# DeltaNet heads with unscaled keys, key lengths carried in per-head decay rows, TensorE's head loop written out, and side products dealt anew

**Profiler page.** How to read it: one execution, slowest core, us unless ns; L and a number is a source line. 1 busy time by engine, 2 the same in 40 slices (tenths; PEclk the granted TensorE clock), 3 DMA queues, 4 the chain that set the end, 5 groups by cost and what they waited for, 6 DMA issues and landing times.

```text
span 2501.6 us, 39690 instructions
## 1 busy us (share of the span) xinstructions
PE 2403.1 (96%) x14448; PEld 1731.6 (69%) x14448; DVE 1007.8 (40%) x2061; ACT 940.0 (38%) x2447; POOL 286.2 (11%) x193
## 2 busy tenths in 40 slices
PE   6989999999999999999999999959999999999998
PEld 3455656566665656565644444649999999999996
DVE  2547574756657574754524423740001000100013
ACT  3154555536464555535421123212222232223213
POOL 0012220302022221301100000000100110111000
PEclk8989999999999999999999999969999999999999
DMA  9521212010111212011333322347886888688864
GB/s 334 212 55 37 68 26 78 22 61 22 44 60 37 68 26 78 1 60 54 106 148 123 138 86 93 127 170 265 290 297 241 278 288 298 237 283 287 298 233 159
DMA packets 198455, 361.94 MB, mean 145 GB/s; under 512 B 8954, under 2 KB 72327, under 8 KB 195243
## 3 DMA queue, kind: packets, MB, share of 16 engines
q1 hardware_dynamic: 192139, 341.77, 39.1%
q0 software_dynamic: 6176, 18.29, 2.9%
HBM read 319.97 MB, written 40.06 MB: 144 GB/s over the span
## 4 chain that ended last, share of the span: by engine, by line
PE 93%; DVE 2%; DMA 2%; ACT 1%; issue 1%; SPq 0%; DVEq 0%; POOL 0%; ACTq 0%; POOLq 0%
PE bank L611 32%; PE bank L2134 20%; PE bank L2148 10%; PE bank L1763 5%; PE bank L1500 4%; PE bank L797 3%; PE bank L1518 2%; PE bank L789 2%; PE bank L866 1%; PE bank L855 1%; PE bank L871 1%; PE bank L782 1%; DMA arena<-in_ada_w 1%; PE bank L846 1%; PE bank L870 1%
## 5 line engine op out<-in xcount | busy, mean ns | idle before, releaser
L611 PE MATMUL bank<-arena 128*128 128x512 f32 (+1 forms) x2496 | 928.2, 497 | 15.2 <-DMA arena<-in_w_in 12.9
L2134 PE MATMUL bank<-arena 128*128 128x144 f32 x4096 | 513.0, 286 | 3.1 <-ACT arena L2182 3.1
L2134 PEld LDWEIGHTS bank<-arena 128*128 128x128 f32 x4096 | 509.7, 190 | 3.2 <-ACT arena L2182 3.2
L611 PEld LDWEIGHTS bank<-arena 128*128 128x128 f32 x2496 | 375.2, 192 | 170.6 <-issue 167.4
L2249 DVE TENSOR_TENSOR arena<-arena,bank 128x144 f32<-128x144 f32 x128 | 39.2, 306 | 700.1 <-ACT arena L2196 700.1
L2148 PE MATMUL bank<-arena 128*128 128x144 f32 x2048 | 257.3, 286 | 0.7 <-DVE arena L2249 0.7
L2148 PEld LDWEIGHTS bank<-arena 128*128 128x128 f32 x2048 | 253.8, 189 | 1.9 <-DVE arena L2249 0.9
L797 PEld LDWEIGHTS bank<-arena 128*128 128x128 f16 x1296 | 98.2, 98 | 169.4 <-issue 156.2
L971 ACT ACTIVATE arena<-bank 128x384 f16<-128x384 f16 (+1 forms) x360 | 160.2, 496 | 139.8 <-PE bank L797 101.8
L2196 ACT ACTIVATE arena<-bank 128x144 f32<-128x144 f32 x128 | 37.5, 293 | 464.2 <-PE bank L2134 464.2
L642 ACT ACTIVATE arena<-bank 128x512 f32<-128x512 f32 (+1 forms) x156 | 76.7, 492 | 252.4 <-PE bank L611 252.0
(11 more groups left out here) (296 smaller groups left out, 2733.7 us busy)
## 6 DMA issues: line engine op xcount, KB each, us to landing
arena<-in_exp_w_gate SPq DMA_DIRECT2D x32, 2048.0 KB, 10.1
arena<-in_exp_w_up SPq DMA_DIRECT2D x32, 2048.0 KB, 15.2
arena<-in_exp_w_down SPq DMA_DIRECT2D x32, 2048.0 KB, 10.9
arena<-in_w_in SPq DMA_DIRECT2D x52, 512.0 KB, 5.2
arena<-in_ada_w SPq DMA_DIRECT2D x24, 1024.0 KB, 7.9
side_dram<-arena SPq DMA_DIRECT2D x20, 576.0 KB, 3.3
arena<-g_dram SPq DMA_DIRECT2D x16, 576.0 KB, 5.0
arena<-in_x_sample SPq DMA_DIRECT2D x16, 512.0 KB, 7.4
```

The costliest lines, as they stand in the source:

```text
L611: ins = nc.tensor.matmul(unit_bank(order, name)[:, 0:n], w[:, k, :], hT3[:, k, at:at + n], start=(k == 0), stop=(k == KD - 1))
L2134: last = nc.tensor.matmul(banks[3 + f % 2][:, m * CAP:(m + 1) * CAP], w_unit[2 * half + m][:, k, col:col + P], xsT[:, k, :], start=(k == 0 ...
```

**Starting point.**

- median of 3 runs: 2503.26 us (2501.55 to 2506.3)
- the profiled execution: 2503.38 us, span 2501.6 us
- PE (TensorE) busy: 2403.1 us, 96% of the span
- DVE / ACT / POOL busy: 40% / 38% / 11%
- chain that ended last: PE 93%, DVE 2%, DMA 2%, ACT 1%
- the products with ones for the length of k (L760): first start 144.3 us, last 1129.3 us (once per head)
- ACT copy of 384 columns out of a bank (L971): mean 496 ns
- ACT copy of a unit out of a bank (L642): mean 492 ns
- DMA arena<-g_dram (576 KB, decay rows spread to 128 partitions): median 5.0 us from issue to landing
- DMA side_dram<-arena (576 KB): median 3.3 us from issue to landing

**Computes.**

```
q = l2norm(q) * (DN_HEAD_DIM ** -0.5)
k = l2norm(k)
...
g = jnp.cumsum(g, axis=-1)
decay = jnp.exp(jnp.where(incl, g[..., :, None] - g[..., None, :], -jnp.inf))
k_beta = k * beta[..., None]
lmat = jnp.where(strict, jnp.einsum('bhnck,bhnsk->bhncs', k_beta, k) * decay, 0.0)
a = lmat + jnp.eye(CHUNK, dtype=jnp.float32)
rhs = jnp.concatenate([v * beta[..., None], k_beta * jnp.exp(g)[..., None]], axis=-1)
sol = lax.linalg.triangular_solve(a, rhs, left_side=True, lower=True, unit_diagonal=True)
...
attn = jnp.einsum('bhnck,bhnsk->bhncs', q, k) * decay
...
# scan over chunks, once per direction
v_new = u_c - w_c @ S
o_c = q_c @ S + attn_c @ v_new
S = S * d_c + k_c.T @ v_new
...
o = o * lax.rsqrt(jnp.mean(o * o, axis=-1, keepdims=True) + EPS)
o = o * onorm_g * jax.nn.silu(gate)
```

**Patch.**

- k stays unscaled. Its nine columns of squared lengths come from ScalarE, out of the banks that hold the turned k (as q's did), and their logarithm is added to the columns of decay sums; the reciprocal lengths go into the factors `ndec` and `kd`, and the factor of q.
- The three products with `ones` per head go, with ScalarE's squares over kT, its Ln and Exp over 1152 columns, and VectorE's scaling of kT.
- The decay rows are no longer turned and stored once for all heads in the prologue. Each head turns 18 columns in three small transposes, VectorE copies them out, a DMA stores them, and two DMAs spread them over the partitions, after the store has landed. VectorE's decay arguments come after that.
- At the head's end the sum of both directions moves from GpSimd to VectorE, and the squares from GpSimd (and a VectorE reduction) to ScalarE.
- `FILLS` and `ORDER` deal the projection matmuls anew (the last looped place, `end2`, gets none), and TensorE's loop over the heads is written out.

```diff
-        g_dram = nc.dram_tensor("g_dram", (2 * H, T), F32).ap()
+        g_dram = nc.dram_tensor("g_dram", (H, 2 * T), F32).ap()
...
+        k_log, k_rec, q_arg = take(NT), take(NT), take(NT)
+        g_cols = take(2 * NT)
+        gcb_k, ndec_k, kd_k = [take(NT) for _ in range(2)], [take(NT) for _ in range(2)], [take(NT) for _ in range(2)]
+        g_rows = take(3 * P)
...
-        def pe_decay_rows(pe):
-            pe.wait_ge(*at_step("gc_ready"))
-            for t in range(NT):
-                last = nc.tensor.transpose(banks[2 + t // 3][0:2 * H, (t % 3) * P:(t % 3 + 1) * P], tab["gc"][:, t, :], ident)
-            last.then_inc(*reach("gT_filled"))
...
-            dve.wait_ge(*at_step("gT_filled"))
-            for b in range(3):
-                last = nc.vector.tensor_copy(gT_rows[0:2 * H, b * 384:(b + 1) * 384], banks[2 + b][0:2 * H, 0:384])
-            last.then_inc(*reach("gT_ready"))
...
-        USES = {0: ["qT", "kT", "kk"], 1: ["nk", "vT", "kq"]}
+        USES = {0: ["kT", "qT", "kk"], 1: ["gT", "vT", "kq"]}
...
-        ORDER = ("q1", "q0", "v0", "k0", "g0", "A0", "B0", "q2", "v1", "v2", "k1", "k2", "g1", "g2", "A1", "A2", "B1", "B2")
+        ORDER = ("q1", "q0", "v0", "k0", "g0", "q2", "A0", "B0", "v1", "v2", "k1", "k2", "g1", "g2", "A1", "A2", "B1", "B2")
...
-        FILLS = {"start": 6, "nk": 5, "qT": 16, "kk": 16, "Y20": 8, "Y21": 8, "Y22": 2, "X0": 1, "X1": 1, "X2": 1, "res": 2, "fix": 4, "end1": 6}
+        FILLS = {"start": 6, "kT": 10, "qT": 24, "kk": 16, "Y20": 4, "Y21": 7, "Y22": 2, "X0": 1, "X1": 1, "X2": 1, "res": 2, "fix": 4, "end1": 6}
...
+        def load_decays(sp, h):
+            all_drained(sp, h, 1, "gT")
+            sp.dma_start(g_dram[bass.ds(h, 1), :].rearrange("o (g r c) -> (o r) g c", g=3, r=6), g_rows[0:6, :].rearrange("p (g c) -> p g c", g=3)).then_inc(sem("g_saved"), 16)
+            sp.wait_ge(sem("g_saved"), 16 * h + 16)
             for d in range(2):
-                if what != "state":
-                    sp.dma_start(grow[d], g_dram[bass.ds(h + d * H, 1), :].to_broadcast([P, T])).then_inc(sem(f"head_in{d}"), 16)
-                if what != "decay":
-                    sp.dma_start(S[d][1], (a["state_dn_fwd"], a["state_dn_bwd"])[d].rearrange("b l h k v -> (b l h k) v")[bass.ds(h * P, P), :]).then_inc(sem(f"head_in{d}"), 16)
+                sp.dma_start(grow[d], g_dram[bass.ds(h, 1), d * T:(d + 1) * T].to_broadcast([P, T])).then_inc(sem(f"head_in{d}"), 16)
...
             def head(h):
+                load_decays(sp, h)
...
+            def turn_tokens(d, name, src):
+                for g in range(3):
+                    if name != "kT":
+                        drained(pe, h, d, name, g)
+                    for i in range(3):
+                        last = nc.tensor.transpose(TRI[d][g][:, i * P:(i + 1) * P], src[:, tcol(3 * g + i):tcol(3 * g + i) + P], ident)
+                    last.then_inc(sem(f"filled{d}"), 1)
             fill("start")
             pe.wait_ge(sem("scan_done"), h + 1)
-            pe.wait_ge(sem("sq_ready"), h + 1)
-            for b, (at, n) in enumerate(SPAN):
-                nc.tensor.matmul(TRI[1][b][:, 0:n], ones, k_square[:, at:at + n], start=True, stop=True).then_inc(sem("filled1"), 1)
-            fill("nk")
+            pe.wait_ge(sem("qk_silu"), 2 * h + 1)
+            turn_tokens(0, "kT", kT)
+            fill("kT")
             pe.wait_ge(sem("qk_silu"), 2 * h + 2)
+            turn_tokens(0, "qT", qT)
+            pe.wait_ge(sem("columns"), 5 * h + 2)
             for g in range(3):
-                for i in range(3):
-                    last = nc.tensor.transpose(TRI[0][g][:, i * P:(i + 1) * P], qT[:, tcol(3 * g + i):tcol(3 * g + i) + P], ident)
-                last.then_inc(sem("filled0"), 1)
+                nc.tensor.transpose(TRI[1][g][0:6, 0:P], g_cols[:, 6 * g:6 * g + 6], ident).then_inc(sem("filled1"), 1)
             fill("qT")
-            for d, name in ((0, "kT"), (1, "vT")):
-                pe.wait_ge(sem("k_normed" if d == 0 else "v_ready"), h + 1)
-                for g in range(3):
-                    drained(pe, h, d, name, g)
-                    for i in range(3):
-                        last = nc.tensor.transpose(TRI[d][g][:, i * P:(i + 1) * P], (kT, vT)[d][:, tcol(3 * g + i):tcol(3 * g + i) + P], ident)
-                    last.then_inc(sem(f"filled{d}"), 1)
+            pe.wait_ge(sem("v_ready"), h + 1)
+            turn_tokens(1, "vT", vT)
...
-                if j == 1:
-                    act.wait_ge(sem("qk_silu"), 2 * h + 1)
-                    nc.scalar.activation(k_square[:, 0:CTX], kT[:, 0:CTX], ACT.Square)
-                    nc.scalar.activation(k_square[:, CTX:T], kT[:, LAT0:LAT0 + LAT], ACT.Square).then_inc(sem("sq_ready"), 1)
...
-            for b, (at, n) in enumerate(SPAN):
-                filled(act, h, 1, "nk", b)
-                nc.scalar.activation(k_square[:, at:at + n], TRI[1][b][:, 0:n], ACT.Ln, bias=eps_c).then_inc(sem("drained1_act"), 1)
-            all_drained(act, h, 1, "nk")
-            nc.scalar.activation(k_square, k_square, ACT.Exp, scale=-0.5).then_inc(sem("rnorm"), 1)
-            evac("nk")
-            for g in range(3):
-                filled(act, h, 0, "qT", g)
-                for i in range(3):
-                    t = 3 * g + i
-                    last = nc.scalar.activation(kq_flat[0][:, t * P:(t + 1) * P], TRI[0][g][:, i * P:(i + 1) * P], ACT.Square, accum_out=q_norm[:, t:t + 1])
-                last.then_inc(sem("drained0_act"), 1)
-            all_drained(act, h, 0, "qT")
-            nc.scalar.activation(q_norm, q_norm, ACT.Ln, bias=eps_c).then_inc(sem("q_ln"), 1)
-            act.wait_ge(sem("q_ln"), h + 1)
-            nc.scalar.activation(q_norm, q_norm, ACT.Exp, scale=-0.5, bias=qscale_c)
+            def squares(name, junk, sums, kept=None):
+                for g in range(3):
+                    filled(act, h, 0, name, g)
+                    for i in range(3):
+                        t = 3 * g + i
+                        last = nc.scalar.activation(junk[:, t * P:(t + 1) * P], TRI[0][g][:, i * P:(i + 1) * P], ACT.Square, accum_out=sums[:, t:t + 1])
+                    if kept is not None:
+                        last = nc.scalar.activation(flat(kept, g), TRI[0][g][:, 0:384], ACT.Copy)
+                    last.then_inc(sem("drained0_act"), 1)
+                all_drained(act, h, 0, name)
+            squares("kT", dm_flat[1], k_rec, ktok)
+            nc.scalar.activation(k_log, k_rec, ACT.Ln, bias=eps_c).then_inc(sem("lengths"), 1)
+            act.wait_ge(sem("lengths"), 3 * h + 1)
+            nc.scalar.activation(k_rec, k_log, ACT.Exp, scale=-0.5).then_inc(sem("lengths"), 1)
+            evac("kT")
+            squares("qT", kq_flat[0], q_norm)
+            nc.scalar.activation(q_norm, q_norm, ACT.Ln, bias=eps_c).then_inc(sem("lengths"), 1)
             evac("qT")
-            for g in range(3):
-                filled(act, h, 0, "kT", g)
-                nc.scalar.activation(flat(ktok, g), TRI[0][g][:, 0:384], ACT.Copy).then_inc(sem("drained0_act"), 1)
 
             for d in range(2):
                 act.wait_ge(sem("gdiff"), 2 * h + d + 1)
                 nc.scalar.activation(dm_flat[d], dm_flat[d], ACT.Exp).then_inc(sem("decay_exp"), 1)
+            act.wait_ge(sem("columns"), 5 * h + 5)
+            nc.scalar.activation(q_norm, q_arg, ACT.Exp, scale=-0.5, bias=qscale_c)
...
-            evac("end1")
+            act.wait_ge(sem("o_added"), h + 1)
+            for t in range(NT):
+                last = nc.scalar.activation(kq[1][:, t, :], kq[0][:, t, :], ACT.Square, accum_out=orow[:, t:t + 1])
+            last.then_inc(sem("o_sumsq"), 1)
             act.wait_ge(sem("o_sumsq"), h + 1)
             nc.scalar.activation(orow, orow, ACT.Ln, scale=1.0 / P, bias=eps_c).then_inc(sem("o_ln"), 1)
             act.wait_ge(sem("o_ln"), h + 1)
             nc.scalar.activation(orow, orow, ACT.Exp, scale=-0.5).then_inc(sem("o_rstd"), 1)
+            evac("end1")
...
             def decay_arguments(d):
                 dve.wait_ge(sem(f"head_in{d}"), 32 * h + 32)
-                if d == 1:
-                    dve.wait_ge(sem("k_normed"), h + 1)
                 for t in range(NT):
                     last = nc.vector.tensor_scalar(dm_flat[d][:, t * P:(t + 1) * P], grow[d][:, t * P:(t + 1) * P],
-                                                   tab["gcb"][:, t, bass.ds(h + d * H, 1)], 0.0, ALU.subtract, ALU.min)
+                                                   gcb_k[d][:, t:t + 1], 16.0, ALU.subtract, ALU.min)
                 last.then_inc(sem("gdiff"), 1)
 
-            decay_arguments(0)
-            dve.wait_ge(sem("rnorm"), h + 1)
-            nc.vector.tensor_tensor(kT[:, 0:CTX], kT[:, 0:CTX], k_square[:, 0:CTX], ALU.mult)
-            nc.vector.tensor_tensor(kT[:, LAT0:LAT0 + LAT], kT[:, LAT0:LAT0 + LAT], k_square[:, CTX:T], ALU.mult).then_inc(sem("k_normed"), 1)
-            decay_arguments(1)
```

(77 more changed lines are left out.)

**Forecast.** TensorE, busy 140.23 of 141 us in a head, was taken to bound the kernel. 2503.3 - 15.6 (products) + 3 (transposes) - 1 (prologue) + 14 (boundary waits) = 2503.7, called 2503 us, range 2488 to 2514.

**Outcome.** About level: a run takes 0.34% more time than it did.

The change makes the kernel slower: 2512.80 us (median of five runs, 2511.02 to 2513.84) against 2503.26 us, a ratio of 1.0034 with a 95% interval of 1.0023 to 1.0046 (the two medians by themselves give 1.0038). TensorE is busy for 7.8 us less (2395.3 against 2403.1 us) in a span that is 9.4 us longer.

A forecast was written before the change was run, and what follows sets the result against it.

The forecast's parts named there:

- the sum of the new waits: At the boundaries of two heads: new TensorE waits of 2.0 us at each of seven boundaries, 14 us in all.
- TensorE bounds the heads: In a head TensorE is busy 140.23 of 141 us, so work leaving it shortens the run and waits lengthen it.
- The products with ones: Removed from TensorE in each head: 2.10 us, about 1.95 after overlap, 15.6 us saved in eight heads.
- The three small transposes: Added to TensorE in each head: a third of nine that take 1.15 us, plus 3 us in all.
- The written-out loop: TensorE's loop over the heads: priced at nothing, since no wait stands at its turn.
- The wait at the turned output: At a head's end: seven matmuls (6.1 us) hide an output norm chain of 6.8 us, leaving 0.7 us of wait.
- the one behind ScalarE's drain of the turned k: At a head's start: turned q waits on about 14 us of ScalarE and VectorE work, another 1.3 us.
- its slower case of 2518 us: Per-head store (2 to 3 us) and spread (5.0 us) of decay rows delay first triangle turns 2 us more a head.
- One microsecond from the prologue: In the prologue: nine transposes go, minus 1 us.

**Why the prediction was wrong.**

The prediction was 2503 us, that is no change, with a range of 2488 to 2514 us. The 2512.80 us lie inside the range; the direction was missed, as the kernel became 0.3 to 0.4% slower. The main cause of the outcome: each head spared TensorE 1.95 us of products for 0.33 us of small transposes, and brought 2.35 us of new waits at the boundary of two heads and 0.5 us more at the first triangle turns. A looped head takes 141.42 us where it took 140.53, and six such periods make 5.2 of the 9.4 us between the profiled executions. What shows it: with the boundary's waits taken away by two edits (ScalarE empties the head's last unit behind the gate's silu, and two projection matmuls are moved to the head's end) the period was 138.96 us and the kernel took 2499.87 us, below the kernel before (ratio 0.9982, 0.9972 to 0.9992). The step that failed is the sum of the new waits: it had 14 us, all at the boundaries. They came to 15.0 us there, and to 5.7 us more at the triangle turns, a term that the sum put at nothing.

1. **That TensorE bounds the heads, and spared work counts only if no wait takes its place: right.** The products with ones, put back as work whose result nothing reads, cost 0.36 us a head in the changed kernel, where they fall into the waits, and 1.94 us where the waits had been taken away. The prediction priced them at 1.95 us.

2. **The three small transposes at 3 us in all: right in size.** They follow each other at 0.11 us, 0.33 us a head, 2.6 us in eight.

3. **The written-out loop at nothing: right.** Alone on the kernel before it took 2504.11 us against 2504.37 us (0.9990 to 1.0009), with the same period.

4. **The new waits at 2.0 us a boundary, 14 us in all: this step failed.** The places at the boundary were right, and their size nearly so. The wait at the turned output was put at 0.7 us and cost 0.88; the one behind ScalarE's drain of the turned k was put at 1.3 us and cost 1.47, 1.07 at the turned q and 0.40 at the decay columns. The chain was added up in durations, and a gap of 0.66 us on TensorE's queue cost 0.88 us of time. The first wait stood at all seven boundaries and the second at six (the last head had none), 15.0 us. What the sum left out are the triangle turns. They lost 0.5 us more in each of the first seven heads, and 2.2 us more in the last (6.4 against 4.1 us), 5.7 us in all; the prediction had such a wait only in its slower case of 2518 us. The other way, a wait of 0.33 us a period that the kernel before had at a projection matmul, behind ScalarE's emptying of a bank, went: 2.0 us in six periods. In one period new waits of 2.85 us less these 0.33 us and less 1.62 us of spared work leave 0.90 us; 0.89 were measured. Over the heads the prediction had 14 us of waits against 12.6 us of spared work, 1.4 us slower; the trace has 18.7 against 13.0, 5.7 us slower.

5. **That the slower case would come from the store and spread of the decay rows: wrong in its cause.** The triangles did wait, but for VectorE's order of work: the arguments of both directions, 4.63 us, now stand behind the copies of v, and start right behind them with no gap, at 443.85 us. The store, put at 2 to 3 us, let the spreads be issued 1.4 us behind it (436.40 and 437.81 us). The two spreads landed at 442.2 and 443.9 us, and the arguments that read them started at 443.85 and 445.6 us; in every head of this trace the rows were there at least 1.6 us before VectorE came to them. Before, one direction's arguments ran ahead of k's scaling and were off this path. That VectorE's order is what holds the first triangle turns is read from this trace; no run changed it. The 2.2 us of the last head stand at later turns. In both traces nearly all of its waits there follow a filling matmul of 128 columns, whose two instructions take 0.44 us against 1.08 us for one of 512 columns, and the new dealing puts 16 such among these turns where 12 stood before. No run tested that.

6. **One microsecond from the prologue: not seen.** TensorE began the first head at 144.8 us before and at 146.6 us after. With the loop alone written out, and so with the same prologue as before, it began at 147.0 us, and in the five other kernels with the new prologue between 144.7 and 147.0 us. The difference is scatter, and 1 us cannot be read against it.

7. **What remains of the difference.** Between the profiled executions it is +1.5 us up to the first turned output (TensorE begins the heads 1.9 us later, and the first head is 0.4 us shorter), +5.2 us in six periods, +0.8 us in the last head, and +1.9 us behind the heads, 9.4 us in all. The last is the clock: a stretch of 6.8 us at the lower level in the last stage, after only, costs 3.3 us, and one of 3.4 us near 1463 us, before only, had cost 1.7. The late stretch was in the traces of the changed kernel and of each of the two edits by itself, at half length with both, and in neither trace with the heads of before. That the change brings it on is not shown, since the two traces with the products put back have none either.

The wait worth understanding is the boundary's. ScalarE empties TensorE's units in program order among its other work. In the changed kernel it waits for the head's last unit (0.83 us idle), moves it (0.60), and only then does three table loads (1.28 each), the gate's silu (1.26), three silus (3.55), nine squares with three copies (3.6) and a logarithm: 13 us during which TensorE has 11 to 12 us of work. Since the chain starts when TensorE's last unit ends, giving TensorE two more matmuls there only moved the wait: the loss at the turned output went from 0.88 to 0 and that at the turned q from 1.07 to 1.95, with the period unchanged at 141.42 us. Moving the unit's copy behind the gate's silu starts the chain at the output norm instead: 0.95 us a head less, 2507.40 us. Only with that edit in place did the two matmuls count: 1.5 us more.

On the table loads, the Trainium skill, "ScalarE: Activation LUTs", section "What ACT_TABLE_LOAD costs", gives about 1.28 us for the load and 1.38 us for a drain with it, 2.66 us for a switch. The trace has the first number and not the second: a copy of 0.60 us starts at 421.04, the load at 421.66, and the silu at 422.95. By the page's figure three switches would take 8 us, an estimate; here they take 3.8 us, and the measurement decides.

**What to carry to other kernels.**

Work taken from a saturated engine is worth what the next chain leaves of it: count the filling work that still stands in front of each wait, and the other engine's chain from the event that starts it, which can be the filling work's own end. When a filler is moved to cover a wait and the period does not change, look for the in-order engine that has to empty that filler. Judge such edits by the period of a loop in the trace, which repeated here within 0.04 us, and test two edits of one chain together, as one by one they gave 0.95 and 0 us and together 2.46.

**What the runs showed of the hardware.**

- A wait of TensorE for 0.66 us in its queue cost 0.88 us from start to start.
- The granted clock falls to half for 3.4 or 6.8 us now and then where TensorE is all but fully busy, and 3.4 us of it cost 1.5 to 1.7 us. The runs of one kernel followed its mean: with both edits those at 0.981 took 2499.8 to 2500.1 us, the one at 0.983 took 2494.78 us and the one at 0.978 took 2503.09 us. The five runs of the changed kernel show no such order: those at 0.983 took 2511.02 and 2513.84 us.
- Nine squares with sums on ScalarE take 0.25 us each out of a bank (L928, 430.65 to 430.90) and 0.29 us each from SBUF (L1018, 417.21 to 417.50).
